# The up product ahead of the previous slot's down product in each expert pass

**Profiler page.** One profiled execution on the slowest core, in us unless ns is written; L12 is line 12 of the kernel. 1 busy time (PEld: TensorE's weight loads), 2 busy tenths in 40 slices (PEclk: granted clock), 3 DMA queues, 4 the chain that ended last, 5 costly groups with the idle time before them and its releaser, 6 DMA issues.

```text
span 2281.3 us, 26985 instructions
## 1 busy us (share of the span) xinstructions
PE 2200.9 (96%) x9461; PEld 1030.9 (45%) x9462; DVE 992.5 (44%) x1790; ACT 648.6 (28%) x850; POOL 377.0 (17%) x418
## 2 busy tenths in 40 slices
PE   6999999999999999979899999999999999999997
PEld 2445665644756658435444333333333333333332
DVE  1983666633725355523636332323232332323236
ACT  1212222221110000002303534443544445353530
POOL 4462115440000000001200111111111111111121
PEclk9999999999999999989997999999999999999999
DMA  8563322301335323141019879999999999999996
GB/s 335 200 204 96 93 56 102 139 25 69 127 130 204 148 74 147 56 167 40 1 48 404 350 301 388 422 421 401 422 417 414 422 411 423 421 411 421 418 404 277
DMA packets 139384, 570.80 MB, mean 250 GB/s; under 512 B 13089, under 2 KB 50134, under 8 KB 88108
## 3 DMA queue, kind: packets, MB, share of 16 engines
q1 hardware_dynamic: 125184, 527.89, 58.6%
q0 software_dynamic: 9632, 24.84, 2.8%
q10 hardware_dynamic: 4492, 17.10, 1.8%
HBM read 544.27 MB, written 32.31 MB: 253 GB/s over the span
## 4 chain that ended last, share of the span: by engine, by line
PE 45%; DMA 6%; DVE 3%; issue 1%; ACT 1%; POOL 1%; SPq 0%; DVEq 0%; POOLq 0%; ACTq 0%
PE banks L2781 33%; DMA expert_ring<-in_w_gate_dram 5%; PE banks L1962 2%; PE banks L2757 2%; PE banks L1842 1%; PE banks L1868 1%; DMA expert_ring<-expert_rows,choice_row 1%; PE banks L2837 1%; POOL probs L1779 0%; POOL expert_ring L2676 0%; PE banks L1980 0%; PE banks L2498 0%; SPq L2479 0%; ACT probs L1798 0%; DVE hT L2487 0%
## 5 line engine op out<-in xcount | busy, mean ns | idle before, releaser
L2781 PE MATMUL banks<-expert_ring,slot_token_gate 128*64 128x512 f32 x2880 | 638.3, 595 | 7.2 <-DVE slot_token_gate L2891 6.6
L2781 PEld LDWEIGHTS banks<-expert_ring,slot_token_gate 128*64 128x64 f32 x2880 | 202.3, 137 | 403.1 <-issue 387.1
L2719 ACT COPY expert_ring<-expert_ring 128x2048 f32 x176 | 324.8, 1896 | 83.1 <-DMA expert_ring<-in_w_gate_dram 69.3
L2781 PE MATMUL banks<-expert_ring,slot_xT_gate 128*64 128x512 f32 x1408 | 319.2, 595 | 0.0
L2899 DVE TENSOR_SCALAR col_onehot<-banks,slot_gates 128x512 f32<-128x512 f32 x45 | 33.8, 750 | 374.5 <-PE banks L2781 374.5
L2487 DVE STREAM_TRANSPOSE hT<-slot_x 64x256 f32<-64x256 f32 x180 | 115.2, 640 | 171.2 <-ACT slot_token_gate L2693 167.5
L2781 PEld LDWEIGHTS banks<-expert_ring,slot_xT_gate 128*64 128x64 f32 x1408 | 97.0, 137 | 184.2 <-issue 184.2
L524 PE MATMUL banks<-hT,weight_ring 128*128 128x512 f32 x320 | 139.5, 594 | 3.9 <-DMA weight_ring<-in_w_in_dram 3.0
L1039 PE MATMUL banks<-hT,weight_ring 128*128 128x512 f32 x256 | 114.7, 598 | 0.0
L1493 PE MATMUL banks<-hT,weight_ring 128*128 128x256 f32 x512 | 112.9, 380 | 1.2 <-PE banks L1501 0.9
L746 PE MATMUL banks<-weight_ring,mixT 128*128 128x512 f32 x256 | 112.2, 594 | 0.0
(11 more groups left out here) (473 smaller groups left out, 2600.6 us busy)
## 6 DMA issues: line engine op xcount, KB each, us to landing
expert_ring<-in_w_gate_dram SPq DMA_DIRECT2D x128, 1024.0 KB, 14.2
expert_ring<-in_w_up_dram SPq DMA_DIRECT2D x128, 1024.0 KB, 13.3
expert_ring<-in_w_down_dram SPq DMA_DIRECT2D x128, 1024.0 KB, 12.0
weight_ring<-in_w_ada_dram SPq DMA_DIRECT2D x12, 2048.0 KB, 10.6
weight_ring<-in_w_in_dram SPq DMA_DIRECT2D x8, 2048.0 KB, 11.5
weight_ring<-in_w_ff_in_dram SPq DMA_DIRECT2D x8, 2048.0 KB, 11.2
weight_ring<-in_w_ff_out_dram SPq DMA_DIRECT2D x8, 2048.0 KB, 12.9
expert_rows<-zeros ACTq DMA_DIRECT2D x4, 4096.0 KB, 20.8
```

Source lines behind the costliest of these rows:

```text
L2719: nc.scalar.copy(flat_ring[:, c * size:(c + 1) * size], flat_ring[:, bass.ds(source + c * size, size)])\
L2781: x = nc.tensor.matmul(ps[h * CAP:(h + 1) * CAP, bank, :], rows(k), X.ring[:, m, k, h * HALF:(h + 1) * HALF], start=(k == 0), stop=(k == K ...
```

**Old kernel.**

- time, median of 3: 2285.11 us (2281.15 to 2285.16)
- profiled execution, its time: 2283.12 us
- profiled execution, span: 2281.3 us
- TensorE matmul busy: 2200.9 us, 96% of the span
- VectorE / ScalarE / GpSimd busy: 992.5 / 648.6 / 377.0 us
- matmuls of the expert products (line 2781) on the chain that ended last: 33% of the span
- loads of expert weights: 128 each of gate, up and down, 1024.0 KB each
- their median time from issue to landing: 14.2, 13.3, 12.0 us

**Reference program.**

```python
def expert_block(args):
    xb, e = args
    gt = jnp.minimum(xb @ w_gate[e] + b_gate[e], SWIGLU_LIMIT)
    up = jnp.clip(xb @ w_up[e] + b_up[e], -SWIGLU_LIMIT, SWIGLU_LIMIT)
    hid = gt * jax.nn.sigmoid(SWIGLU_ALPHA * gt) * (up + 1.0)
    return hid @ w_down[e] + b_down[e]
```

**Patch.** In each pass the up product of slot `i` now stands ahead of the down product of slot `i - 1`, and the turn of the gate rows stands between the up product's halves. On VectorE the scaling of the down product's result (`result`) is moved behind the work on the gate rows (`gate`), as its input now comes later.

```diff
             if not first:
                 turn_up(i - 1)
             product(lambda k: xTg[:, k, :], B_G, 0, range(PARTS // 2, PARTS), now, i)
+            pe.wait_ge(q["xu_ok"], i + 1)
+            pe.wait_ge(q["u_copied"], i)
+            product(lambda k: xTu[:, k, :], B_U, 1, range(PARTS // 2), now)
+            turn_gate(i)
+            product(lambda k: xTu[:, k, :], B_U, 1, range(PARTS // 2, PARTS), now)
             if not first:
                 down(i - 1, need(pe, i - 1), True)
-            turn_gate(i)
-            pe.wait_ge(q["xu_ok"], i + 1)
-            pe.wait_ge(q["u_copied"], i)
-            product(lambda k: xTu[:, k, :], B_U, 1, range(PARTS), now)
...
             turn_x(i + 1)
             if not first:
                 hidden(i - 1)
-                result(i - 1, False)
                 dve.wait_ge(q["hT_ok"], i)
             gate(i)
+            if not first:
+                result(i - 1, False)
```

**Estimate beforehand.** The prediction took matmuls and weight loads to bind the expert stage together. Up-product stalls over six groups, 6 x 13 = 78 us, less a few of the 9 us of waits, gave +76 us: 2361 us, range 2310 to 2400.

**Effect.** Change in run time: +7.7%.

The changed kernel takes 2457.36 us (median of 4 runs, 2452.7 to 2461.65) beside 2283.13 us of the kernel before (again a median of 4): 1.0772 times as long, with a 95% interval of 1.0754 to 1.079, or 174 us more. The profiled execution spans 2450.9 us beside 2281.3 us.

What follows compares the result with a forecast made beforehand.

Steps and rivals of the forecast that it cites:

- What binds: Expert stage: matmuls and weight loads bind together, TensorE busy 197.98 of 200 us, DMA share 1.01 at 419 GB/s.
- The small gain: Product's waits for hidden rows, 6.6 us, and copied up rows, 4.1 us: at most about 9 us come off.
- The three stalls that were named: Up products stall about 3, 7 and 3 us per group of five experts, up loads queued behind down loads.
- the sum of the stalls of a group: A group of five experts goes from 157.82 to about 171 us; six groups, 6 x 13 = 78 us.
- The way to the other side: Queue holds enough loads ahead, no up product starves, only 9 us of waits disappear: 2276 us; faster by over 0.2%: 0.10.

**Why the direction was right and the size was not.**

**The main cause.** A pass is TensorE's work on one slot of 64 rows; the experts come in groups of five with seven passes, and each weight matrix is loaded in four parts. The swap of the two products turned round the order in which weight buffers come free, and the load queue went on asking in the old order; up products then waited for weights that could have been asked for earlier. Those waits are 124.0 us in 45 places, where the kernel before had none of that kind. With the list alone reordered to the new order of releases, up ahead of down behind one-slot experts, the kernel took 2336.91 instead of 2457.36 us; with up ahead of the gate loads too, at the first expert after a two-slot one, it took 2307.58 us.

**What binds: right.** The forecast said that matmuls and loads bind together, with the DMA at 419 GB/s and full. After the change the middle of the stage ran at 343 to 355 GB/s with TensorE busy 87 to 89% of the time. With half the bytes in each load, both pass orders ran within 10 us of each other.

**The small gain: right.** At most 9 us were to come off the waits for the hidden and the copied up rows. They fell by 6.4 us together, from 10.7 to 4.3 us. The turn between the halves, tried alone, was worth nothing: 1.0007 times the time.

**The three stalls that were named: right places, too small.** Stalls of 3, 7 and 3 us in each group of five experts, 13 us, were forecast behind one-slot experts. In a group TensorE waits 4.71, 4.78 and 5.52 us there before the first part, 15.0 us, and the first half of the product then takes 5.08, 5.35 and 5.85 us instead of 3.60 us, 5.5 us more. That makes 20.5 us, and the three stalls are alike where 3, 7 and 3 were expected.

**The step that failed: the sum of the stalls of a group.** The forecast added 13 us to a group's 157.82 us and got about 171; a group takes 187.39 us. It left out two things.
- Two more up products wait, those of the first expert after a two-slot one, for 4.17 us (in three waits) and 3.28 us. The forecast named no stall there, and they are fed in another way: there the list has the up load behind a gate load, and this waits for ScalarE's copies of the gate before it. That chain was fast enough when the up product came 15 us into the pass; it isn't when it comes 7.8 us into it. In the trace one such up load is issued at 1971.40 us and the gate product of the pass that needs it starts at 1971.51 us. Putting up ahead of the gate at these places, on top of the first reordering, took the kernel from 2336.91 to 2307.58 us.
- A stalled up product waits for more than its first part. The parts land about 2.5 us apart, and at full clock TensorE is through one in 1.8 us, so it catches up with the loads and stands again until the fourth has landed. In the trace this shows as slow matmuls more than as idle time, because behind such waits the granted clock was 0.50 to 0.62 (0.50 is 1.2 GHz) over the first 2 us and the first half of the product took 5.08 to 6.52 us where 3.60 us is its time at 1.00. In a group that is 9.33 us, in the kernel 48.6 us of matmul time. The Trainium skill's page "TensorE: Matmul & The Clock Gate", under "HAM oscillation — how this bites in real kernels", describes this pattern, matmuls that run slow behind waits for loads; the trace agrees, with 630 ns as the mean of the up and down products' records instead of 595 ns.

How much of the 48.6 us is the clock's own? The matmuls of the fourth part began 0.04 to 1.39 us after its landing, under 12 us together in the 29 up products that wait for their first part. By this estimate a clock that held would have given back about 12 us at most, and the rest would have been waits for the later parts. A run that kept TensorE at work ahead of each wait brought back 595 ns, but gave the loads more time too, so no run shows the clock's share by itself. Behind one wait of 3.54 us the clock stayed at 1.00, and there TensorE stood again, 0.60 us before the second part and 0.52 us before the fourth.

By the numbers of one group: 15.0 + 7.45 us of waits and 9.33 us of longer matmuls, less about 1.4 us of waits for the hidden and the copied up rows that went, makes the 30.4 us that were measured. From the fourth of the stage's 32 down loads to the last there are 5.6 such groups, and the time between these two loads grew from 876.6 to 1044.8 us, by 168 of the 174 us.

**The way to the other side**, enough loads queued ahead that no up product starves, did not happen: the up and down matrices have one place each, so the next one cannot be asked for before its place is free, and from 1300 us on the queue stood still for 680.1 us in waits for TensorE's releases, 452.2 us before.

**What to carry to other kernels.**

Where a queue works through a fixed list of loads and each load waits for its buffer, the list has to name the buffers in the order in which the compute frees them; whoever reorders the compute reorders the list with it, or a wait at the head holds back loads whose places are free. When both the engine and the DMA are near full, write down for each buffer when it is freed, which entries stand ahead of it and when it is wanted, for every buffer and not only those that the change touches. And a stall of TensorE is not priced by its idle time alone, nor are slow matmuls behind it a second cost as they stand: set the landing of the last part against the first matmul on it, to see what the engine was waiting for all along.

**What the runs showed of the hardware.**

- After idle times of 4.71, 4.78, 5.52 and 3.28 us ahead of an up product, its first 16 matmul records took 5.08 to 6.52 us instead of 3.60 us, and the granted clock was 0.50 to 0.62 over the first 2 us.
- The length of the idle time alone did not decide it. After one of 2.72 us (at 1607.62 us) the clock fell to 0.50 and 16 records took 5.51 us; after those of 2.90, 3.24 and 3.54 us (at 1982.18, 2279.03 and 1794.62 us) it stayed at 1.00 and the first 8 records took 1.94 us.
- Four loads of 1024 KB issued within 2 us landed about 2.5 us apart (9.8 to 15.6 us after issue), while TensorE at full clock needed 1.8 us for the work on one of them.
- The median time from issue to landing of the 1024 KB down loads fell from 12.0 to 7.9 us, while that of the up loads stayed at 13.4 us (13.3 before). It fits that a down load now starts on an emptier DMA (its share was 0.42 in a stretch that a down load ends) with the up loads right behind it; no run tried this alone.
